# Two-layer block in float32 on one core: row squares by bank, the delta rule's front in single steps, early k and v loads, modulated rows as a stream

**Profile.** One profiled execution on the slowest core, in us unless ns is written; L12 is line 12 of the kernel. 1 busy time (PEld: TensorE's weight loads), 2 busy tenths in 40 slices (PEclk: granted clock), 3 DMA queues, 4 the chain that ended last, 5 costly groups with the idle time before them and its releaser, 6 DMA issues.

```text
span 4309.6 us, 44218 instructions
## 1 busy us (share of the span) xinstructions
PE 3712.2 (86%) x17841; PEld 3044.9 (71%) x17841; DVE 1972.2 (46%) x3406; ACT 1251.3 (29%) x2062; POOL 298.4 (7%) x374
## 2 busy tenths in 40 slices
PE   7799999898578999999998678576785689999998
PEld 5577877777365788888876566465775568877876
DVE  5654243444564533333343545444555544444542
ACT  3133232233323322322232443221121222223321
POOL 1000000000000000000000000034331000000000
PEclk9889898899789999999999899788897899999999
DMA  3512111111243533333333211211112332233322
GB/s 110 88 52 64 43 56 57 48 51 57 79 162 121 187 133 127 142 113 132 117 118 114 70 66 56 71 57 40 28 37 75 111 98 79 82 116 125 98 91 76
DMA packets 147920, 382.05 MB, mean 89 GB/s; under 512 B 46734, under 2 KB 49539, under 8 KB 147716
## 3 DMA queue, kind: packets, MB, share of 16 engines
q1 hardware_dynamic: 125204, 305.07, 21.7%
q0 software_dynamic: 22512, 74.14, 5.9%
HBM read 325.07 MB, written 54.07 MB: 88 GB/s over the span
## 4 chain that ended last, share of the span: by engine, by line
PE 51%; DVE 10%; DMA 4%; ACT 4%; issue 3%; POOL 2%; POOLq 0%; SPq 0%; DVEq 0%; ACTq 0%
PE bank L1844 32%; PE bank L1925 12%; PE bank L1849 4%; DMA scratch_x<-x 1%; DVE acc L2539 1%; PE bank L1855 1%; DVE wlo L2297 1%; ACT whi L2061 1%; DMA x<-scratch_x 1%; DMA conv<-scratch_conv 1%; DVE prod L2650 0%; DVE X L2653 0%; PE bank L1913 0%; PE bank L1941 0%; PE bank L1940 0%
## 5 line engine op out<-in xcount | busy, mean ns | idle before, releaser
L2297 DVE TENSOR_TENSOR wlo<-raw,whi 128x1024 fp32r<-128x1024 f32 (+1 forms) x421 | 504.2, 1202 | 979.5 <-ACT whi L2061 977.6
L1844 PE MATMUL bank<-half_hi,whi 128*128 128x512 f32 x1672 | 667.8, 399 | 16.8 <-DVE h_lo L2327 8.9
L1844 PE MATMUL bank<-half_hi,wlo 128*128 128x512 f32 x1672 | 664.0, 397 | 0.0
L1844 PE MATMUL bank<-half_lo,whi 128*128 128x512 f32 x1672 | 663.0, 397 | 0.0
L2061 ACT ACTIVATE whi<-raw 128x1024 fp32r<-128x1024 f32 (+1 forms) x421 | 433.9, 1036 | 572.0 <-PE bank L1925 273.1
L1844 PE MATMUL bank<-h_hi,whi 128*128 128x512 f32 x1032 | 420.7, 408 | 3.0 <-DVE h_lo L2423 1.6
L1844 PE MATMUL bank<-h_hi,wlo 128*128 128x512 f32 x1032 | 412.7, 400 | 0.0
L1844 PE MATMUL bank<-h_lo,whi 128*128 128x512 f32 x1032 | 411.7, 399 | 0.0
L1844 PEld LDWEIGHTS bank<-half_hi,whi 128*128 128x128 f32 x1672 | 316.3, 189 | 91.3 <-issue 19.3
L1844 PEld LDWEIGHTS bank<-half_lo,whi 128*128 128x128 f32 x1672 | 316.6, 189 | 74.8 <-issue 0.5
L1844 PEld LDWEIGHTS bank<-half_hi,wlo 128*128 128x128 f32 x1672 | 315.6, 189 | 72.7
(11 more groups left out here) (378 smaller groups left out, 5436.3 us busy)
## 6 DMA issues: line engine op xcount, KB each, us to landing
raw<-in_t_ffn_in_dram SPq DMA_DIRECT2D x88, 512.0 KB, 4.5
raw<-in_t_up_dram SPq DMA_DIRECT2D x88, 512.0 KB, 3.5
raw<-in_t_mod_dram SPq DMA_DIRECT2D x48, 512.0 KB, 3.6
raw<-in_t_ffn_out_dram SPq DMA_DIRECT2D x44, 512.0 KB, 3.6
raw<-in_t_down_dram SPq DMA_DIRECT2D x44, 512.0 KB, 3.5
raw<-in_t_glu_dram SPq DMA_DIRECT2D x32, 512.0 KB, 3.5
raw<-in_t_qk_dram SPq DMA_DIRECT2D x24, 512.0 KB, 3.5
scratch_x<-x POOLq DMA_DIRECT2D x24, 512.0 KB, 4.8
```

The costliest lines, as they stand in the source:

```text
L1844: done = pe.matmul(out, lhsT, rhs, start=n == 0, stop=n == len(terms) - 1)
L2297: dve.tensor_tensor(st.lo, st.raw, st.hi.bitcast(F32), ALU.subtract).then_inc(sems["weight_dve"], 1)
```

**Old kernel.**

| what | before |
|---|---|
| median of three executions | 4305.19 us (4304.44 to 4306.77) |
| profiled execution: its time, its span | 4311.44 us, 4309.6 us |
| busy share PE, DVE, ACT, POOL | 86, 46, 29, 7% |
| TensorE busy, granted clock, 2450 to 2550 us (squares) | 82.85 of 100 us, 0.93 |
| TensorE busy, granted clock, 2800 to 2900 us (delta rule) | 71.26 of 100 us, 0.85 |
| TensorE busy, granted clock, 2900 to 3000 us | 67.50 of 100 us, 0.83 |
| TensorE busy, granted clock, 3000 to 3100 us | 78.24 of 100 us, 0.88 |
| TensorE busy, granted clock, 3300 to 3350 us (norms of o) | 19.07 of 50 us, 0.67 |
| TensorE's waits, 2434 to 2610 us | for acc L2193 (silu) 18.0 us, for pu L2557 (pooling) 11.8 us |
| first L2620 of the opening's second and third pair, in the chain | at 2756.36 and 2764.14 us, then at 2772.19 us |
| in the chain there | PE L1849 x16 3.80 us, POOL masked L1815 1.07 us, issue 0.89 us |

**Reference program.**

```python
p = h @ w_in
qkv = silu(depthwise_conv(p[..., Q_OFF:Z_OFF], conv_qkv))       # 5 taps
q, k, v = (split_heads(a) for a in split(qkv, 3, axis=-1))
q, k = l2_normalize(q), l2_normalize(k)      # x * rsqrt(sum(x*x) + eps)
# gated_delta_rule, chunks of 64, forward and backward in time:
kb = k_c * b_c
lower = where(strict, einsum('bhnid,bhnjd->bhnij', kb, k_c) * decay, 0)
t_inv = triangular_solve(lower + eye, eye)
u_c = t_inv @ (v_c * b_c)
w_c = t_inv @ (kb * exp(gcum))
k_dec = k_c * exp(g_last - gcum)
attn = where(incl, (q_c * dk ** -0.5) @ k_c.T * decay, 0)
def step(s, n):                              # the recurrence
    v_new = u_n - w_n @ s
    s_new = s * exp(gl_n) + kd_n.T @ v_new
    o_n = qd_n @ s + a_n @ v_new
o = rms_norm(o_f + flip(o_b), o_norm) * silu(z)
x = x + gt1 * rms_norm(concat(o, pooled) @ w_out, g_post_mix)
x = x + gt2 * rms_norm(conv_glu_ffn(hx, w_up, conv_ffn, w_down), g_post_ffn)
```

**Modification.** The four squares with accumulated sums of a bank become one square of the whole bank on ScalarE and one sum on VectorE; the scaling of a bank, four copies on ScalarE, becomes one product on VectorE. In the front the kT squares of a pair are issued on TensorE before the next pair's decay, the step takes one turn of the pump where it took two, and a pair's pack follows the next pair's L, save for the fourth of each batch. `substitute` yields less often. The kv load is a step of its own at the start of `prepare`. The modulated rows run as a stream beside the first norms of o.

```diff
-    def modulated_row(self, row, spread, gain, index, free):
+    def modulated_row(self, row, spread, gain, index, free, done):
         self.add("row_load", src=broadcast(gain, D), dst=row[:, :], free=latest(free), sem=f"in_row{index}")
         landed = self.count(f"in_row{index}", 16)
         st = self.add("row_spread", "row", dve=1, dst=spread[:, :, :], free=latest(free), ready=self.mod_ready,
                       src=self.mod[:, index * KD:(index + 1) * KD, 0].unsqueeze(2).to_broadcast([P, KD, P]))
         spread_done = st.dve_done
+        yield
         for h in range(2):
             b, bank_free = self.take()
             cols = slice(h * HALF, (h + 1) * HALF)
@@ -1043,7 +1044,8 @@
                           spread=[spread[:, 4 * h + k, :] for k in range(4)], spread_done=spread_done, landed=landed,
                           row=row[:, cols])
             self.release(b, st.dve_done)
-        return [st.dve_done]
+            yield
+        done.append(st.dve_done)
...
-                one = self.add("qkv_square", "qkv", act=len(part), bank=self.bank[b], bank_free=bank_free, full=self.full(b),
+                n = len(part)
+                one = self.add("qkv_square", "qkv", act=1, dve=1, bank=self.bank[b], bank_free=bank_free, full=self.full(b),
                                pieces=[acc[:, t:t + P] for t in part], silu=silu, free=row_free, width=width,
-                               squares=[(row[:, t0 + k, :], self.bank[b][:, k * P:(k + 1) * P], norms[r][:, t0 + k:t0 + k + 1])
-                                        for k in range(len(part))])
+                               y=self.bank[b][:, 0:n * P], square=row[:, t0:t0 + n, :], total=norms[r][:, t0:t0 + n])
                 yield
             if held:
-                st = self.add("qkv_root", "qkv", act=1, dve=1, root=norms[r][:, 0:len(tiles)], squared=one.act_done,
+                st = self.add("qkv_root", "qkv", act=1, dve=1, root=norms[r][:, 0:len(tiles)], summed=one.dve_done,
                               bias=tiny[:, 1:2] if j < 4 else tiny[:, 0:1], tiny_ready=tiny_ready)
                 root_done = st.dve_done
                 yield
-            for n, b in enumerate(held):
-                t0 = 4 * n
-                st = self.add("qkv_scale", "qkv", act=len(tiles[t0:t0 + 4]), root_done=root_done,
-                              scaled=[(row[:, t0 + k, :], self.bank[b][:, k * P:(k + 1) * P], norms[r][:, t0 + k:t0 + k + 1])
-                                      for k in range(len(tiles[t0:t0 + 4]))])
-                self.release(b, st.act_done)
+            for k, b in enumerate(held):
+                n = len(tiles[4 * k:4 * k + 4])
+                st = self.add("qkv_scale", "qkv", dve=1, root_done=root_done, dst=row[:, 4 * k:4 * k + n, :],
+                              y=self.bank[b][:, 0:n * P].rearrange("p (t c) -> p t c", c=P),
+                              root=norms[r][:, 4 * k:4 * k + n].unsqueeze(2).to_broadcast([P, n, P]))
+                scaled = st.dve_done
+                self.release(b, st.dve_done)
...
+            def pack(q, slot, L, done):
+                nonlocal masked_free
+                j, packed_tile, pack_free = packed.next()
+                st = self.add("pack", "front", pool=1, dve=1, L=L, lower=done, masked=masked, masked_free=latest(masked_free),
+                              own=own[:, :].unsqueeze(1).unsqueeze(3).to_broadcast([P, DH, NB, BLK]), consts=consts,
+                              pack=packed_tile[:, :, :], pack_free=latest(pack_free), out=f"out_pack{j}",
+                              target=s["blocks"][q, 0, slot].rearrange("h b (r c) -> (b r) h c", c=BLK))
+                masked_free = [st.dve_done]
+                token = self.count(f"out_pack{j}", 16)
+                packed.free[j] = [token]
+                written[q].append(token)
+
+            made = None
             for n, (q, slot, d, t) in enumerate(jobs):
                 while len(begun) <= n:
                     while lower.busy():
                         yield
                     begin()
-                if n + 1 < len(jobs) and len(begun) == n + 1 and not lower.busy():
-                    begin()
                 while t not in turned_ready:
                     yield
                 i, L, decayed = begun[n]
                 b2, f2 = self.take()
+                st = self.add("lower_square", bank=self.bank[b2], bank_free=f2, full=self.full(b2), turned=turned_ready[t],
+                              kT=[kT[:, t, h * P:(h + 1) * P] for h in range(DH)])
+                if n + 1 < len(jobs) and len(begun) == n + 1 and not lower.busy():
+                    begin()
                 one = self.add("lower", "front", dve=4, L=L, decayed=decayed, ready=latest(self.gates_ready),
-                               bank=self.bank[b2], bank_free=f2, full=self.full(b2), turned=turned_ready[t],
-                               kT=[kT[:, t, h * P:(h + 1) * P] for h in range(DH)],
-                               beta=[self.beta[:, t, DH * d + h:DH * d + h + 1] for h in range(DH)])
+                               bank=self.bank[b2], full=st.full, beta=[self.beta[:, t, DH * d + h:DH * d + h + 1] for h in range(DH)])
                 self.release(b2, one.dve_done)
                 lowers[d][t] = (i, L, one.dve_done)
-                yield
-                j, pack, pack_free = packed.next()
-                st = self.add("pack", "front", pool=1, dve=1, L=L, lower=one.dve_done, masked=masked, masked_free=latest(masked_free),
-                              own=own[:, :].unsqueeze(1).unsqueeze(3).to_broadcast([P, DH, NB, BLK]), consts=consts, pack=pack[:, :, :],
-                              pack_free=latest(pack_free), out=f"out_pack{j}",
-                              target=s["blocks"][q, 0, slot].rearrange("h b (r c) -> (b r) h c", c=BLK))
-                masked_free = [st.dve_done]
-                token = self.count(f"out_pack{j}", 16)
-                packed.free[j] = [token]
-                written[q].append(token)
+                if made:
+                    pack(*made)
+                made = (q, slot, L, one.dve_done)
+                if slot == 3:
+                    pack(*made)
+                    made = None
...
-                for _ in range(4 if q else 1):
+                for _ in range(2 if q else 1):
                     yield
                 st = self.add("block_sign", "subst", dve=2, M=gathered, N=at["N"], landed=landed, free=latest(block_free[q % 2]))
                 gathered_free = [st.dve_done]
-                for rows in ((1, 2, 3, 4, 5, 6), (7, 8, 9, 10), (11, 12, 13), (14, 15)):
+                for rows in ((1, 2, 3, 4, 5, 6, 7, 8), (9, 10, 11, 12), (13, 14, 15)):
...
         def prepare(d, t):
+            i, kvt, kv_free = kv[d].next()
+            self.add("kv_load", src=s["qkv"][t, :, DW:3 * DW], kv=kvt[:, :], kv_sem=f"in_kv{d}",
+                     kv_free=latest(kv_free, self.qkv_stored))
+            landed = self.count(f"in_kv{d}", 16)
             while t not in inners[d]:
                 yield
...
-            i, kvt, kv_free = kv[d].next()
-            landed = self.count(f"in_kv{d}", 16)
             k3 = kvt[:, 0:DW].rearrange("p (h c) -> p h c", h=DH)
             v3 = kvt[:, DW:2 * DW].rearrange("p (h c) -> p h c", h=DH)
             split = [P, DH, NB, BLK]
-            one = self.add("expand", g, pool=4, sem=g, m=m, free=latest(mfree), src=s["qkv"][t, :, DW:3 * DW], kv=kvt[:, :],
-                           kv_sem=f"in_kv{d}", kv_free=latest(kv_free, self.qkv_stored), landed=landed, k3=k3, v3=v3, c_landed=c_landed,
+            one = self.add("expand", g, pool=4, sem=g, m=m, free=latest(mfree), landed=landed, k3=k3, v3=v3, c_landed=c_landed,
...
-        for work, n in ((turning, 2), (making, 2 * 4), (solving, 1), (turning, 2), (solving, 1)):
+        for work, n in ((turning, 2), (making, 4), (solving, 1), (turning, 2), (solving, 1)):
...
-        gain_ready = self.modulated_row(gain, spread, a["g_post_mix_2"], 2, free)
-        self.post_ready = self.modulated_row(self.post, spread, a["g_post_ffn_2"], 5,
-                                             latest(free, gain_ready, self.total(*[f"bank{b}" for b in range(8)])))
+        gain_ready, self.post_ready = [], []
+
+        def modulated_rows():
+            yield from self.modulated_row(gain, spread, a["g_post_mix_2"], 2, free, gain_ready)
+            yield from self.modulated_row(self.post, spread, a["g_post_ffn_2"], 5,
+                                          latest(free, gain_ready, self.total(*[f"bank{b}" for b in range(8)])), self.post_ready)
...
-        self.streams = [[rows(0, ready[0])]]
+        self.streams = [[rows(0, ready[0])], [modulated_rows()]]
...
-        elif kind == "expand":
+        elif kind == "kv_load":
...
-        elif kind == "lower":
+        elif kind == "lower_square":
...
-            for dst, y, total in st.squares:
```

(16 more changed lines are left out.)

**Effect.** Change in run time: -0.47%.

The changed kernel takes 4286.20 us (median of four, 4277.69 to 4290.01) against 4304.81 us for the kernel before (4303.88 to 4306.77). The medians are 18.6 us apart; the ratio is 0.9953, with a 95% interval of 0.994 to 0.9966, which stands for 15 to 26 us less. The forecast was 42 us less. One execution of all, of the kernel with the new squares alone, took 12,620 us; it is left out of that kernel's figures, and as it is the one that was profiled, that kernel has no trace that is used here. The profiled execution is the quickest of the four, 4277.69 us, and the one of before, 4311.44 us, is slower than all four of before; the traces are therefore 33.7 us apart, and the difference of the medians is the smaller one to go by.

What follows compares the result with a forecast made beforehand. The kernel was taken as TensorE-led (86% busy), but thin where it changes. Terms 8 + 25 + 8 + 2 + 7 = 50 us, cut to 42 us for other waits, gave 4263 us, range 4230 to 4292.

Steps and rivals of the forecast that it cites:

- the squares of the q and k rows: Squaring of q and k rows: ScalarE's 66 us becomes 12 us, VectorE takes 28 us; 8 us less.
- the delta rule's body: Delta rule: mask one job later no longer holds C back on GpSimd; 25 us less of TensorE's 65.8 us wait.
- its opening: Start of the delta rule: three intervals between jobs, 7.7 us apart, get shorter; 8 us less.
- the early k and v loads: Preparation in the delta rule: less wait for the kv tile, of 18.1 us; 2 us less.
- the modulated rows: Around the delta rule's end: two gain loads hide behind the norms, VectorE's products stay, of 12.9 us; 7 us less.
- waits that come up in their place: Other waits take up some of the 50 us, as the recurrence also sets the pace; 42 us left.
- TensorE's wait for C: Delta rule: 65.8 us, as GpSimd makes C behind a mask that waits 85.6 us for L; under half goes.
- TensorE's exposed 3.8 us: Delta rule's opening: exposed TensorE time in each 7.7 us between jobs, of which part was to go.
- the 18.0 us wait for the silu: Squares' stretch: TensorE waits 18.0 us for the silu queued behind the squares; part of the 8 us gain.
- The way to the other side: VectorE, waiting in order for squares and late packs, delays weight splits and recurrence: about 4318 us; chance of slower 0.04.

Runs made afterwards that it cites:

- The three parts alone: Kernel before with only the new squares, only the delta rule's parts, or only the modulated rows: 4300.43, 4298.53 and 4293.97 us, each against 4307.89 us.

**Why the direction was right and the size was wrong.**

The forecast was 42 us less; measured were 18.6 us less (4286.20 against 4304.81 us, ratio 0.9953, interval 0.994 to 0.9966). It went the right way and the time lies in the range of 4230 to 4292 us, but the size is under half. The terms were 8 us for the squares of the q and k rows, 25 for the delta rule's body, 8 for its opening, 2 for the early k and v loads and 7 for the modulated rows, with 8 us taken off the sum of 50 for waits that come up in their place.

**The step that failed: 25 us from the delta rule's body, taken as under half of TensorE's wait for C.** The body, from first to last expansion of the inverse, took 428.6 us after the change and 425.2 us before, with at least 6 us of chance between two executions of the same instructions. The reasoning looked at one edit of the front, the mask that follows the next pair's L, and put another at nothing without a reason: a pair's L and pack now come in one turn of the round-robin and no longer in two. The runs part them. With mask and pack put back to their own pair's L and the single turn kept, the kernel took 4297.10 us and the body 448.8 us: beside the single turn the late mask is worth 11 us by medians, 20 us in the profiled body. With the late mask kept, a second turn for each pair, and the block inverse's old yields, it took 4261.99 us and the body 411.6 us; with the old yields alone 4287.58 us and 426.0 us. So the single turn costs 25.6 us by medians, 17.0 us in the traces between the opening and the last vn, and this is the main cause of the small gain. The second turn was not tried with the change's own yields of the block inverse; with the single turn those made no difference (4286.20 and 4287.58 us).

With that one yield put back the time is what the forecast said, 4263 us, but in part by luck: the body then gains 13.6 us and not 25, and the opening (16.1 us) and the end (10.1 us) make up for it, where 8 and 7 us were forecast.

**The wait for C was no measure of the gain.** It fell from 65.8 to 42.8 us in like stretches of 400 us, and the body won nothing; in the kernel of 4261.99 us it is 69.0 us. The reading was that C is late because the mask ahead of it on GpSimd waits for L. GpSimd's wait for its mask did fall, by 23.1 us, but its wait for VectorE's T ahead of C rose by 25.4 us (71.9 to 97.3 us), so the two together did not fall (157.5 and 159.8 us). T is the inverse as widened so far.

**How the single turn costs its time stays open.** The front's job is laid down as one block on all engines; the reading would be that it holds the recurrence's matmuls and updates in their order. Two waits seem to support it. VectorE's wait before the state update, in stretches of 400 us, is 12.2 us before, 64.9 us after, 12.5 us with two turns; the time, over the whole delta rule, in which TensorE stands before the matmuls that lead to vn with no releaser shown is 2.5, 31.0 and 2.5 us. But with the block inverse's old yields and the single turn they are 46.7 and 10.6 us at an unchanged 4287.58 us, and with the k and v tile loaded only once they are 40.4 and 31.7 us in the shortest body but one, 404.8 us. Neither is a price, then, any more than the wait for C. That the one yield costs 25.6 us is shown; which instructions it holds, and how much comes by TensorE's clock (0.89 against 0.87 in the body), is not.

**The opening was undersized.** It was put at 8 us, as three intervals of 7.7 us shortened by mask and hand-over (2 us) and part of TensorE's exposed 3.8 us. From the load of the constants to the first load of packed blocks it went from 41.5 to 25.1 us, 16.4 us. With mask and pack at their own pair's L, and of the edits that reach the opening only the kT squares issued ahead of the next pair's decay, L follows L at 3.8 us instead of 7.8 us and the opening took 28.4 us: the kT squares gave about 12 us, 3.9 us for each interval, which is all of the exposed time and not a part of it. The late mask gave the rest, down to 1.9 to 2.6 us from L to L.

**The modulated rows: right, and undersized.** The two gain loads left the chain; the products hid as well, where the forecast left them in. Forecast were 7 us. From the last vn to the first matmul of w_out it is 37.3 us after and 48.2 us before, 10.9 us; with this part alone the kernel took 4293.97 against 4307.89 us.

**The squares: size about right, reason off.** ScalarE's load fell from 66 to 11 us as counted, VectorE took on 25 us, and the 18.0 us wait for the silu, which was to shrink, is 17.2 us. The run of squares took 168.3 us against 168.9 us in the two traces, and over ten traces it is about 3 us shorter; the way from first square to the delta rule is 3 us or more shorter. With this part alone the kernel took 4300.43 against 4307.89 us (ratio 0.9985, interval 0.9972 to 0.9997); 8 us were forecast. Which wait gave way is not shown.

**The early k and v loads: no gain is seen, and the wait that was to shrink grew.** The 2 us were to come from less wait for the kv tile; GpSimd's wait for it went from 19.8 to 33.8 us, while its wait for Wc, the load that comes ahead of it in each preparation, fell from 36.4 to 22.7 us. No run has this edit alone. The load is asked for earlier in the plan, but it leaves SyncE just behind the store of the packed blocks, which waits for VectorE: VectorE's packed ends at 2875.77 us, store at 2875.80 us, load at 2876.26 us, GpSimd goes on at 2880.27 us after 7.13 us of waiting. Moved to ScalarE's queue it stood behind ScalarE's waits in the same way, and the kernel took 4282.72 us. The Trainium skill, page "DMA: Bandwidth & Descriptors", section "Anatomy of one DMA — SWDGE (gpsimd) path", says that "DMA engines do not wait on semaphores" and that a wait is made by the sequencer that issues the transfer, before it is sent; the trace agrees, with 0.1 us between the end of the store's issue and the start of the load's. What the forecast did not see is how much lies there: with the tile loaded once and used again (so wrong k and v rows in 18 of 20 preparations) the changed kernel took 4252.30 us, 34 us less. The kernel before gains 19.0 us by the same edit, so the cost is an old one.

**The way to the other side did not come about.** It was that VectorE, waiting in order for squares and late packs, delays the recurrence, about 4318 us, a figure without a sum. The kernel of 4261.99 us has both the new squares and the late packs.

The three parts alone won 7.5, 9.4 and 13.9 us, about 31 us in all, and together 18.6 us. Each has an interval of about 5 us to either side, so an overlap among them is not shown.

**What to carry to other kernels.**

Price a change of order by the distance between two milestones of the stretch, not by the wait that it makes shorter: here the wait for C fell by 23 us with nothing won, and it was longest in the quickest of the kernels that do all the work. Where a round-robin lays down the work of several streams, count each yield that a change adds or takes away as an edit of its own; here a yield taken away cost 25.6 us, where the kernel with it put back is 43.2 us quicker than the one before. A transfer asked for early is early only if no instruction ahead of it on its issuing queue still has to wait.

**What the hardware showed that was not expected.**

Executions of one kernel differ by more than many of the effects looked for. The four of the changed kernel are 12 us apart, and the quicker ones show a higher mean granted clock of TensorE: 4277.69 us at 0.922, 4284.20 us at 0.921, 4288.20 us at 0.919 and 4290.01 us at 0.918. In the first of them TensorE has its full clock (1.00) from 3150 to 3250 us and is busy 93.5 of 100 us; in the trace of the kernel before it is 0.88 with 81.8 us, though in a stretch that holds partly other work. Whether the clock makes an execution quick or a busier TensorE is granted more of it these runs do not show. The four executions of before beside them are 3 us apart, but in another set, on one chip, twenty executions of the kernel before lie between 4297.94 and 4314.50 us. A difference of 5 us between two single traces of this kernel says nothing.
